# Memory attention: cache pairs and weight blocks spread over the steps

### What is the reference?

```python
# D_MODEL 2048, N_MEM 256, XA_HEADS 4, XA_DIM 512, DEC_BATCH 128, DEC_SEQ 8
def memory_xattn_sublayer(x, ln_g, w_xq, w_xo, mk, mv):
    B, T, _ = x.shape
    h = rmsnorm(x, ln_g)
    q = (h @ w_xq).reshape(B, T, XA_HEADS, XA_DIM).astype(jnp.float32)
    s = jnp.einsum('bthd,bnhd->bhtn', q, mk.astype(jnp.float32)) * (XA_DIM ** -0.5)
    p = jax.nn.softmax(s, axis=-1)
    o = jnp.einsum('bhtn,bnhd->bthd', p, mv.astype(jnp.float32)).reshape(B, T, D_MODEL)
    return x + o.astype(x.dtype) @ w_xo
...
    yp, ... = mixer_sublayer(yp, ...)
    yp = memory_xattn_sublayer(yp, ..., mk_p, mv_p)
    ys = memory_xattn_sublayer(ys, ..., cache_mem_k[l], cache_mem_v[l])
    yp = ffn_sublayer(yp, ...)
```

### What was edited?

Every block of the cache now takes five steps, with one pair in each but the first. The eight memory products of head 1 stand in one step, the sample's output product of head 1 two steps later, and GpSimd asks for at most one weight block in a step, behind the pair.

```diff
 STEPS = ([(("xq", 1, u), (), ((0, u),)) for u in range(8)]
-         + [(("xq", 2, u), ((0, 2 * u), (0, 2 * u + 1)) if u < 4 else (), tuple((1, 4 * u - 24 + i) for i in range(4)) if u >= 6 else ()) for u in range(8)]
+         + [(("xq", 2, u), ((0, 2 * u), (0, 2 * u + 1)) if u < 4 else (), tuple((1, i) for i in range(8)) if u == 7 else ()) for u in range(8)]
          + [(("xq", 3, u), ((1, 2 * u), (1, 2 * u + 1)) if u < 4 else (), ()) for u in range(8)]
          + [(None, (), ((2, 2 * u), (2, 2 * u + 1))) for u in range(4)]
          + [(None, (), tuple((3, 4 * u + i) for i in range(4))) for u in range(2)]
...
-M_FROM = (0, 6, 10, 14, 18, 23, 30, 35, 40, NSTEP + 4)
+M_FROM = (0, 5, 10, 15, 20, 25, 30, 35, 40, NSTEP + 4)
 CSTEP = [(m, s - M_FROM[m]) for m in range(9) for s in range(M_FROM[m], M_FROM[m + 1])]
-SAMPLE_AT = {11: 0, 19: 1, 31: 2}
+SAMPLE_AT = {11: 0, 21: 1, 31: 2}
 
 
 def pairs_at(m, off):
 
-    if m == 8:
-        return ()
-    return {1: (0,), 2: (1,), 3: (2, 3)}.get(off, ()) if M_FROM[m + 1] - M_FROM[m] == 4 else (off - 1,) if 1 <= off <= 4 else ()
+    return (off - 1,) if m < 8 and off >= 1 else ()
...
             for i in range(2):
                 pool.dma_start(out=k.MKV[:, i, :], in_=k.w_xo[6 + i]).then_inc(*S["d_e%d" % i].tick("xo"))
-        while done + 2 < len(k.W.blocks) and k.freed[done - NSLOT] <= step:
+        if done + 2 < len(k.W.blocks) and k.freed[done - NSLOT] <= step:
             weights(done, done + 1)
             done += 1
```

### What did one profiled run look like?

One profiled execution on the slowest core, in us unless ns is written; L12 is line 12 of the kernel. 1 busy time (PEld: TensorE's weight loads), 2 busy tenths in 40 slices (PEclk: granted clock), 3 DMA queues, 4 the chain that ended last, 5 costly groups with the idle time before them and its releaser, 6 DMA issues.

```text
span 2315.4 us, 33222 instructions; the slowest of 8 cores (2287.5 to 2315.4 us)
## 1 busy us (share of the span) xinstructions
PE 2147.7 (93%) x13136; PEld 1096.2 (47%) x13136; DVE 849.5 (37%) x1284; ACT 488.7 (21%) x972; POOL 117.4 (5%) x225
## 2 busy tenths in 40 slices
PE   5999999999999998859657999999999999999998
PEld 2445555555554654324323454444544545445443
DVE  3425677752221150324234114324143142340417
ACT  2333366630000152211244200000000000000013
POOL 0000000000000000111110000000000000000000
PEclk8999999999999999979888999999999999999999
DMA  9343258878569837875985553444334344335324
GB/s 236 133 94 55 37 120 171 194 165 172 98 105 188 155 67 115 144 128 105 176 142 106 99 102 55 73 73 73 55 68 78 56 73 73 62 66 93 71 55 164
DMA packets 48261, 248.74 MB, mean 107 GB/s; under 512 B 5744, under 2 KB 8304, under 8 KB 25712
## 3 DMA queue, kind: packets, MB, share of 16 engines
q0 software_dynamic: 31824, 184.60, 47.2%
q1 hardware_dynamic: 16288, 62.03, 8.1%
HBM read 410.60 MB, written 20.59 MB: 186 GB/s over the span
## 4 chain that ended last, share of the span: by engine, by line
PE 85%; DMA 9%; DVE 3%; issue 2%; ACT 1%; POOL 0%; DVEq 0%; SPq 0%; ACTq 0%; POOLq 0%
PE PS L374 41%; PE PS L1180 12%; PE PS L434 5%; PE PS L422 5%; PE PS L786 4%; DMA RA<-ck 4%; PE PS L851 3%; PE PS L1151 2%; PE PS L384 2%; DMA RA<-cv 2%; PE PS L893 1%; DMA RX<-xs 1%; PE PS L407 1%; PE PS L716 1%; DMA RX<-xprev 1%
## 5 line engine op out<-in xcount | busy, mean ns | idle before, releaser
L374 PE MATMUL PS<-RH,SL 128*128 128x512 bf16 (+2 forms) x5424 | 906.3, 328 | 2.5 <-DVE RX L1728 2.0
L374 PEld LDWEIGHTS PS<-RH,SL 128*128 128x128 bf16 x5424 | 460.3, 98 | 443.2 <-issue 3.9
L1978 DVE TENSOR_TENSOR RA<-oo,PS 128x512 bf16<-128x512 f32 x128 | 64.6, 558 | 620.2 <-PE PS L374 609.7
L1180 PE MATMUL PS<-SL,RA 128*128 128x512 bf16 x1296 | 282.4, 379 | 1.6 <-DVE RA L1986 1.0
L2039 DVE TENSOR_TENSOR RX<-RX,PS 128x512 f32<-128x512 f32 x360 | 245.7, 687 | 74.0 <-PE PS L1180 53.8
L1543 ACT ACTIVATE oo<-PS 128x512 f32<-128x512 f32 x128 | 54.8, 498 | 882.8 <-PE PS L374 862.9
L1180 PEld LDWEIGHTS PS<-SL,RA 128*128 128x128 bf16 x1296 | 125.7, 98 | 155.5 <-issue 5.5
L422 PE MATMUL PS<-RH,SL 128*128 128x512 bf16 (+2 forms) x816 | 138.7, 325 | 1.1 <-DVE RA L1769 0.6
L786 PE MATMUL PS<-SL,RA 128*128 128x512 bf16 x576 | 127.6, 383 | 3.1 <-DVE RX L1867 3.1
L851 PE MATMUL PS<-RH,SL 128*128 128x512 bf16 (+1 forms) x672 | 119.2, 333 | 2.4 <-DVE RX L1931 1.7
L422 PEld LDWEIGHTS PS<-RH,SL 128*128 128x128 bf16 x816 | 67.6, 97 | 62.9 <-issue 1.4
(11 more groups left out here) (223 smaller groups left out, 1687.2 us busy)
## 6 DMA issues: line engine op xcount, KB each, us to landing
SL<-w_in POOLq DMA_DIRECT2D x24, 1024.0 KB, 12.2
SL<-w_gate POOLq DMA_DIRECT2D x22, 1024.0 KB, 9.1
SL<-w_up POOLq DMA_DIRECT2D x22, 1024.0 KB, 8.9
SL<-w_down POOLq DMA_DIRECT2D x20, 1024.0 KB, 8.1
RA<-ck POOLq DMA_DIRECT2D x32, 512.0 KB, 9.7
RA<-cv POOLq DMA_DIRECT2D x32, 512.0 KB, 10.6
RX<-xp SPq DMA_DIRECT2D x13, 1024.0 KB, 7.8
RX<-xprev SPq DMA_DIRECT2D x8, 1024.0 KB, 18.0
```

The costliest lines, as they stand in the source:

```text
L374: ins = pe.matmul(psf(k, b0 + i, n), w[:, kc, 128 * c:128 * c + 128], src[:, kc, t0:t0 + n], start=kc == 0, stop=kc == KC - 1)
L1180: ins = pe.matmul(psf(k, down_bank(n)), k.hid[:, g % 2, k_, 128 * t:128 * t + 128], w[:, k_, co:co + 512], start=k_ == 0, stop=k_ == 3)
L1978: dve.tensor_tensor(out=k.hid[:, g % 2, i % 4, t0:t0 + n], in0=k.gsb[:, t0:t0 + n], in1=psf(k, bank, n), op=ALU.mult).then_inc(*S["v_hid"] ...
```

### What were the times without the change?

| | |
|---|---|
| time, median of 3 runs | 2323.63 us (2323.04 to 2326.95) |
| profiled execution, its own time | 2317.33 us |
| its span, slowest core | 2315.4 us (cores: 2287.5 to 2315.4) |
| TensorE busy (matmuls) | 93% of the span |
| VectorE, ScalarE busy | 37%, 21% |
| DMA, mean of the span | 107 GB/s |
| core 6, 1000 to 1050 us | TensorE busy 26.92 us, granted clock 0.76 |
| core 6, 1050 to 1100 us | TensorE busy 44.40 us, granted clock 0.97 |
| core 6, 1100 to 1150 us | TensorE busy 29.43 us, granted clock 0.83 |
| core 6, 1200 to 1250 us | TensorE busy 26.68 us, granted clock 0.80 |

### What was predicted before the run?

TensorE sets the pace from about 900 to 1270 us and waits for data. Waits and slow clock of 74 us, minus 30, give 44, less about 2 for the slowest core, 42 us: 2282 us, range 2264 to 2303.

### Did it help?

New time over old: 0.9829, so faster.

The median is 2285.73 us against 2323.86 us of the kernel before beside it. The ratio is 0.9829 with a 95% interval of 0.9812 to 0.9846: faster by 1.7%, about 40 us. One of the four executions behind the median of 2285.73 us took 2389.39 us, with a lower granted clock on the cores of one die; such executions, which other kernels here have too, are left out of the ratio, of the median of 2284.15 us that remains, and of all that follows.

The account below looks back on a forecast made before the run.

Parts of the forecast that it names:

- TensorE sets the pace in this stage and has to wait for data: From about 900 to 1270 us TensorE sets the pace, waiting 58.5 us for key tiles and 9.7 for value tiles.
- Both parts were credited together: Pairs asked for behind several weights make the waits; asking two steps ahead, with at most one weight before, spreads both.
- The size of the waits that go: At most about 68 us of tile waits and 6 of slow clock go; 30 stay or are new, leaving 44.
- Head 3's first query weight: Where head 3's query weight is first used, 6 us of wait was estimated.
- First memory products of head 2: Where the memory products of head 2 begin, 10 us of wait was estimated.
- Light steps with head 3's output weights: In the light steps with head 3's output weights, 10 us of wait was estimated.
- The empty stretches of the queue: In the light steps between bursts of requests, the queues fall from about 175 GB/s to 2 to 35.
- The softmax of the cache scores: Now followed by an almost empty step, this softmax costs some 4 us more.
- The clock: Some 6 us of slow clock (0.76 to 0.83) behind the tile waits can go at most.
- 2 us less for the slowest core: About 2 us is taken off the 44 us sum for the slowest core, leaving 42 us.
- The way to a slower time: Spread weights come too late for every light-step group; each wait moves there whole, plus softmax waits: 2328 us; slower 0.04.

### Why was the prediction right in its direction and sum, and where its terms missed?

**The main cause.** The kernel is 1.7% faster because TensorE waits less for cache tiles: on core 6 the waits on key tiles fell from 58.5 to 2.8 us, on the mean core from 53.5 to 7.1. They were the time that weight blocks of 1 MB, up to four at once, took in the same transfer queue ahead of a pair of tiles that was needed within one or two steps. With only the limit of one block in a step, and the uneven steps kept, the ratio to the kernel before was 0.989, against 0.983 for the whole change; with only the even steps (five steps for every cache block, one pair in a step, all free weight blocks asked for at once) it was 0.996. With the fourteen weight blocks of this stage cut to an eighth and nothing else changed, so that the output is not the reference's, the kernel before took 2261 us and its waits on key tiles on core 6 fell to 8.2 us.

**TensorE sets the pace in this stage and has to wait for data: right.** The stage of memory attention became 45.3 us shorter on core 6, with the same number of instructions and 2.0 us less of matmul time.

**Both parts were credited together: incomplete.** The prediction said that two pairs in a step and weights in bursts make the waits, and gave no shares. Measured on the mean core over all executions, the limit on weights alone gives 25.2 us, the even steps alone 3.8, both 34.1 (in the stage of one profiled execution each: 22.5, 0.5 and 31.1). So the even steps are worth some 9 us beside the limit on weights, and 4 or less without it. Alone, they give the pair one step of 5 us more, while a pair behind three blocks reached its product 28 us after its request. With small weights both parts together gained 0.9 us, so it is not a short queue by itself that makes the even steps pay.

**The size of the waits that go: right in sum, in part by luck.** The most that could go was put at 74 us (68 of waits on tiles, 6 of slow clock), and what stays or is new at 30, of which 26 were waits for transfers and 4 the softmax: 44 us for the stage, where core 6 gained 45.3. But on core 6 all waits for transfers, those on weights too, went from 74.5 to 27.6 us, 47 less where 42 had been forecast, and the clock gave 2 us for 6; the two errors cancel. One by one:

- Head 3's first query weight: 6 us forecast, 4.3 measured.
- First memory products of head 2: 10 forecast, 11.3 measured on core 6 and up to 16.0 (core 4). It is the largest wait left, 14.2 us on the mean core. About a third of it is not the bytes of the weights: with weights of an eighth 4.6 us stay on the mean core and 5.3 on core 6, where the second block, asked for two steps ahead behind a pair, took 10.3 us to land.
- Light steps with head 3's output weights: 10 forecast, none measured on those weights, 2.8 us on a value pair. This term was mis-sized. The wait just before it gives the queue time to catch up, as it seems; both had been counted.
- Small waits that no term had, 9 us: 4.8 for the first output weight, ahead of everything that the change moves (it was 6.3 before; the prediction named it and then left it out of the sum), three of 1.3 to 1.6 us and one of 0.2. They made up for the term that was too large.

**The empty stretches of the queue: there, but not in light steps of TensorE.** The prediction had the rate fall in the light steps between bursts, and elsewhere in it light steps are those with little work for TensorE. In the kernel before the slices at 34 and 21 GB/s are 979 to 991 us and 1085 to 1097 us. TensorE does query products and output tiles then, steps of 8 to 9 us without a cache product, so no tile comes free, and GpSimd waits 19.4 us (to 992.93 us) before it may ask again. The bursts came just after, in the short steps.

**The softmax of the cache scores: right in size, another place.** Four us more were forecast. The product after the softmax (3.6 us before, 3.8 after) hardly waits longer. The prompt's attention does, 6.5 us against 2.5, since ScalarE does the cache's exponentials ahead of its copy. It comes with the even steps: 6.1 us with them alone, 2.5 with the limit on weights alone. This is the longest of these waits, timeline of ScalarE and then of TensorE, core 6 of the kernel after:

```profile
1102.48 0.47 ACT L1469 ACTIVATE RA<-PS,stat 128x256 bf16<-128x256 f32 x1 [2.17 <-DVE stat L1907]
...
1104.30 0.61 ACT L1448 ACTIVATE RA<-PS 128x512 bf16<-128x512 bf16 x1
```

```profile
1105.05 1.86 PE L935 MATMUL PS<-MKV,RA 128*128 128x256 bf16 x8 [4.12 <-ACT RA L1448]
```

**The clock: too much was promised.** About 6 us of slow clock behind the waits were counted in the 74. The granted clock of the stage rose from 0.91 to 0.94 and TensorE's busy time fell by 2.0 us, as the waits that are left (11.3 us, and the chain of softmax waits after it) are followed by slow products too: the products with the prompt's keys took 1.86 us for eight there and 1.04 elsewhere.

**2 us less for the slowest core: mis-sized.** The sum was made on core 6, the one that waited most, and its span went from 2315.4 to 2270.7 us, 44.7 less. But the core that waits most gains most. After the change the stage takes 465 to 475 us on all cores, against 490 to 513, and others are the slowest: core 4 entered the stage at 862.8 us against 854.7 in the kernel before, and waits 16.0 us for head 2's weights. The time is that of the slowest core, and it fell by about 40 us. So this term was about 5 us, not 2. Why the cores enter the stage at up to 865 us in one run and at 850 to 858 in another, with the same code ahead of it, is left open.

**The way to a slower time did not come.** It was that the spread weights come too late and each wait moves whole to the light steps. Of 74.5 us of waits for transfers on core 6 27.6 were left in the whole stage, 11.3 of them at the beginning of the light steps.

**What bounds the stage now.** A transfer of 1.05 MB takes 6 us in the full slices (about 175 GB/s), and the kernel after fills nearly all slices: from 920 to 1226 us none is under 90 GB/s. With the weights cut the mean stage is 24.9 us shorter still, and the waits for transfers fall from 31.9 to 10.5 us on the mean core, so most of what is left waits for bytes. Tiles and weights lie in memory as f32 and arrive as bf16, and the loads read twice what they land: with the weights cut 12.85 MB fewer landed through GpSimd's queue on a core (171.75 for 184.60) and 25.69 MB fewer were read from memory (384.91 for 410.60). So some 350 GB/s are read, an estimate, for 175 that land. The Trainium skill, "DMA: Bandwidth & Descriptors", section "Bandwidth", puts what each of the two cores of a memory domain gets at about 358 GB/s when both stream; the trace agrees roughly, with full slices at 160 to 190 GB/s landed, which is 320 to 380 read.

### What carries over to other kernels?

In one queue, a load with a deadline pays for every byte asked for ahead of it; a load whose slot is free early is not urgent. Hand out the patient loads one at a time between the urgent ones, and count steps of slack in microseconds of the shortest steps against the bytes in the queue. More slack gained little here while the bursts remained (0.4% against 1.7%), and the gain of the worst core is not that of the kernel: read the stage on all cores, as another core may set the end.

### What did the runs show of the hardware that I had not expected?

The queue kept its order strictly enough to be costed by addition. In the kernel with the even steps alone, on core 6, a pair was asked for 5 us after three weight blocks, themselves 4 us after another pair, and was used 28 us after its request. The first pair had landed 10.7 us after the first request, the next three blocks 7.9, 5.9 and 6.0 us after one another, and the last pair 6.1 us later: 37 us for 5.2 MB. So the last three took the 6 us each that a full queue needs, and the first two some 6.5 us more than that together. This is a part of why the waits of that kernel came out longer than forecast (18.9 us for 9, 20.8 for 15). The Trainium skill, "DMA: Bandwidth & Descriptors", section "Two DMAs through the same engine are not ordered", says that within one queue of one engine descriptors start in order but are pipelined; this trace agrees as far as it goes, with landings in the order of the requests, and does not show the starts.

The cores do not share the delay evenly. With the same program the stage took 489.9 us on core 2 and 513.2 on core 6, and with its weights cut 444.6 to 447.7 on all of them, so there the spread came with the bytes. (The changed kernel kept its spread of 10 us with the same cut, 441.5 to 451.3.)
